# The four taps of a convolution spread over four ticks instead of two

**Profile.** One profiled execution on the slowest core, in us unless ns is written; L12 is line 12 of the kernel. 1 busy time (PEld: TensorE's weight loads), 2 busy tenths in 40 slices (PEclk: granted clock), 3 DMA queues, 4 the chain that ended last, 5 costly groups with the idle time before them and its releaser, 6 DMA issues.

```text
span 3129.4 us, 39035 instructions
## 1 busy us (share of the span) xinstructions
PE 2528.7 (81%) x11946; PEld 1155.9 (37%) x11946; DVE 2181.7 (70%) x5587; ACT 683.9 (22%) x2500; POOL 2022.9 (65%) x2133
## 2 busy tenths in 40 slices
PE   7985888878987788877988788877988788877666
PEld 4561353234423353334423353334423353332101
DVE  2437877688757877688757877687757877687553
ACT  3211222112312232112311232122311232111111
POOL 0015667766776677766776667766776667766775
PEclk9987999878988899879997899878987889877666
DMA  7058999999999999999999999999999999999998
GB/s 260 16 176 326 419 398 419 419 419 384 412 418 419 419 395 412 419 415 399 407 413 419 415 389 410 419 419 393 408 413 419 415 387 411 419 419 393 413 420 357
DMA packets 340269, 1212.72 MB, mean 388 GB/s; under 512 B 41096, under 2 KB 41744, under 8 KB 340064
## 3 DMA queue, kind: packets, MB, share of 16 engines
q0 software_dynamic: 304128, 1107.43, 87.9%
q1 hardware_dynamic: 35936, 102.80, 8.5%
HBM read 1205.21 MB, written 4.87 MB: 387 GB/s over the span
## 4 chain that ended last, share of the span: by engine, by line
PE 34%; DMA 31%; DVE 15%; issue 11%; POOL 7%; ACT 2%; POOLq 0%; SPq 0%; DVEq 0%; ACTq 0%
DMA ring<-peer_v,idxv 20%; PE bank L526 18%; PE acc L526 14%; DMA ring<-peer_u,idx 11%; POOL ring L502 7%; DVE ring L1903 6%; PE xcur L526 1%; DVE xc L1626 1%; ACT coefv L1054 1%; DVE kw L1547 1%; DVE topi L1549 1%; DVE tops L1548 0%; DVE tops L1546 0%; DVE topi L1550 0%; DVE idxv L1605 0%
## 5 line engine op out<-in xcount | busy, mean ns | idle before, releaser
L526 PE MATMUL acc<-ring,wv 128*32 128x512 f32 x4224 | 1268.5, 711 | 525.9 <-DMA ring<-peer_v,idxv 381.9
L1903 DVE SCALAR_TENSOR_TENSOR ring<-ring,xcur 128x1024 f32<-128x1024 f32 x1056 | 1283.2, 1219 | 571.2 <-DMA ring<-peer_u,idx 558.8
L502 POOL DMA_INDIRECT ring<-peer_u,idx x1056 | 1017.7, 964 | 636.7 <-issue 469.0
L502 POOL DMA_INDIRECT ring<-peer_v,idxv x1024 | 971.6, 949 | 440.4 <-issue 253.7
L526 PEld LDWEIGHTS acc<-ring,wv 128*32 128x32 f32 x4224 | 170.7, 116 | 1174.9 <-DMA ring<-peer_v,idxv 854.8
L526 PEld LDWEIGHTS bank<-xT,win 128*128 128x128 f32 (+1 forms) x2304 | 270.6, 186 | 105.6 <-issue 97.6
L526 PE MATMUL bank<-xT,win 128*128 128x128 f32 (+1 forms) x2304 | 303.6, 287 | 3.5 <-ACT xT L1054 2.6
L1054 ACT ACTIVATE wv<-rep,coefv 128x32 f32<-128x32 f32 x1024 | 258.6, 312 | 54.8 <-PE acc L526 53.2
L526 PEld LDWEIGHTS bank<-xT,qk 128*128 128x128 f32 x1024 | 151.8, 235 | 86.4 <-issue 86.4
L526 PE MATMUL bank<-xT,qk 128*128 128x128 f32 x1024 | 164.4, 326 | 0.0
L526 PEld LDWEIGHTS bank<-xT,t 128*128 128x128 f32 x1024 | 122.5, 196 | 52.0 <-issue 52.0
(11 more groups left out here) (327 smaller groups left out, 2247.1 us busy)
## 6 DMA issues: line engine op xcount, KB each, us to landing
qk<-wq SPq DMA_DIRECT2D x64, 512.0 KB
t<-wq SPq DMA_DIRECT2D x64, 512.0 KB, 6.6
ring<-peer_u,idx POOLq DMA_INDIRECT x1056, 7.7
ring<-peer_v,idxv POOLq DMA_INDIRECT x1024, 7.4
win<-w_in SPq DMA_DIRECT2D x6, 2048.0 KB, 13.3
ring<-wq SPq DMA_DIRECT2D x16, 512.0 KB, 4.7
xn<-x_prompt SPq DMA_DIRECT2D x8, 512.0 KB, 6.9
wout<-w_out SPq DMA_DIRECT2D x1, 4096.0 KB, 20.2
```

What stands on the lines that cost most here:

```text
L502: pool.indirect_dma_start(out=ring[:, slot, :], out_offset=None, in_=(peer_u, peer_v)[which], in_offset=bass.IndirectOffsetOnAxis(ap=rows_ ...
L526: return nc.tensor.matmul(out, lhsT, rhs, start=start, stop=stop)
L1903: stt(row, row, 1.0, xcur[:, :], ALU.mult, ALU.mult, accum_out=dots[:, column(b, e):column(b, e) + 1]).then_inc(s_dot, 1)
```

**Starting point.**

- median of 3 runs: 3140.22 us (3137.27 to 3148.39)
- profiled execution: 3131.3 us, span 3129.4 us
- TensorE / VectorE / GpSimd / ScalarE busy: 81% / 70% / 65% / 22%
- DMA: 387 GB/s over the span; about 419 GB/s in most of its 40 slices
- the dots (L1903), 1056: 1283.2 us busy, 1.22 us each
- the blocks' taps (L1624 and L1626), 32 and 96 instructions: 8.9 us and 27.3 us busy
- VectorE idle ahead of the first tap, until `xl`: 24.7 us, 8 times

**Task.**

```python
def causal_conv(xl, hist, w, b):
    T = xl.shape[1]
    full = jnp.concatenate([hist.astype(xl.dtype), xl], axis=1)
    out = full[:, 0:T] * w[0]
    for j in range(1, CONV_W):
        out = out + full[:, j:j + T] * w[j]
    return out + b, full[:, -(CONV_W - 1):]
...
        act = jax.nn.gelu(jnp.einsum('td,thkd->thk', xb, u_tab[e]).astype(jnp.float32)) * gate
        return jnp.einsum('thk,thkd->td', act.astype(xb.dtype), v_tab[e])
```

**Change tried.** Before, `conv` does two taps per call, at ticks 44 and 45. After, it does one tap per call, at ticks 43 to 46, with the wait for `xl` in the first of them. The copy that keeps the last three columns of `xl` for the next block moves from tick 46 to 47. The same instructions are issued, for the first pass and for the blocks.

```diff
-T_CONV = 44
+T_CONV = 43
...
             def conv(src, out, n, at):
 
-                for j in range(CONV_W // 2 * at, CONV_W // 2 * at + CONV_W // 2):
-                    for f in range(FT):
-                        row = src[:, f, j:j + n]
-                        if j == 0:
-                            last = ts(out[:, f, 0:n], row, cw[:, f, 0:1], vec[:, convb][:, f:f + 1], ALU.mult, ALU.add)
-                        else:
-                            last = stt(out[:, f, 0:n], row, cw[:, f, j:j + 1], out[:, f, 0:n], ALU.mult, ALU.add)
-                    if j < CONV_W - 1:
-                        link(last)
+                for f in range(FT):
+                    row = src[:, f, at:at + n]
+                    if at == 0:
+                        last = ts(out[:, f, 0:n], row, cw[:, f, 0:1], vec[:, convb][:, f:f + 1], ALU.mult, ALU.add)
+                    else:
+                        last = stt(out[:, f, 0:n], row, cw[:, f, at:at + 1], out[:, f, 0:n], ALU.mult, ALU.add)
+                if at < CONV_W - 1:
+                    link(last)
                 return last
...
             def mixer(w, tick):
-                if tick in (T_CONV, T_CONV + 1):
+                if T_CONV <= tick < T_CONV + CONV_W:
 
                     if tick == T_CONV:
                         dve.wait_ge(s_xl, streams_before(w) + 1)
                     last = conv(xl, xc, P, tick - T_CONV)
-                    if tick == T_CONV + 1:
+                    if tick == T_CONV + CONV_W - 1:
                         last.then_inc(s_xc, 1)
-                if tick == T_CONV + 2:
+                if tick == T_CONV + CONV_W:
                     dve.wait_ge(s_xc, streams_before(w) + 1)
                     link(dve.tensor_copy(xl[:, :, 0:CONV_W - 1], xl[:, :, P:P + CONV_W - 1]))
```

**After the run.** Slower: a run takes 0.86% more time than it did.

Timed again side by side, the kernel before took 3137.2 us (median of 7 runs, 3124.66 to 3148.39) and the changed one 3159.41 us (7 runs, 3154.82 to 3175.15): ratio 1.0086, interval 1.0058 to 1.0115. The change makes the kernel slower by 0.9%, about 22 us by the medians. The profiled execution of after took 3166.85 us, so it lies 7 us above its median; its span is 3164.9 us, 35.5 us over the one before.

What follows compares the result with a forecast made beforehand. The row gathers were taken to bound the kernel, at about 419 GB/s in most slices; 7 blocks x 1.1 us gave 8 us, half of it taken as 4 us, hence 3144 us, range 3131 to 3158 us.

Steps and rivals of the forecast that it cites:

- no work is removed: In seven of eight blocks, where VectorE convolves between expert dots: the same work stays; size none.
- `xl` comes no sooner: At the first tap's wait: nothing ahead of `xl` is moved, so its data still come at 783.75 us.
- the dot of tick 44 falls behind the wait: VectorE at the wait for `xl`: a dot of about 1.15 us moves behind it, ending near 786.1 instead of 780.8 us.
- the dot of tick 47: VectorE behind the taps: this dot was claimed to end about 1.1 us later.
- the gate rows come about 1.1 us later: VectorE's gate rows behind the dot of tick 47: claimed about 1.1 us later.
- the slot of the late dot of tick 44 is mostly hidden: Ring slot for the U row five ticks on: 5.3 us delay mostly hidden, gather issued only at 787.17 us after a TensorE sum.
- TensorE's wait for the gate rows grows from 0.81 to about 1.9 us: TensorE waiting for VectorE's gate rows: its wait of 0.81 us was claimed to become about 1.9 us.
- rows already gathered would absorb about half of a delay of 1.1 us per block: Later gathers, with some microseconds of rows in flight: about half of 1.1 us absorbed, leaving 4 us over 7 blocks.
- The upper bound of 8 us: Whole kernel: 7 blocks x 1.1 us, 8 us if all of the delay reaches the end.
- The rival: Tap run of 2.31 us broken up: gathers spared 1.8 us per block, 13 us faster, about 3127 us; over 0.3% faster 0.09.

**Why the prediction was wrong.**

Main cause of the outcome (0.9% slower, 3159.41 against 3137.2 us): the convolution's first tap, begun one tick sooner, puts one dot product behind the wait for `xl`; the gate rows come 1.4 us later, TensorE waits 1.5 to 1.7 instead of 0.4 to 0.9 us for them, and in five of seven blocks its granted clock then falls to 1.2 of 2.4 GHz. In four of them a burst of 2.03 us then takes 3.76 us, TensorE's next sum of expert rows (that of tick 50) ends 21 instead of 16.9 us behind `xl`, and a gather stands some 3 us for the ring slot which that sum frees; in the block that was followed closely the transfers fall from 418 to 324 GB/s for 15 us. With TensorE kept busy by six idle matmuls during that wait and nothing else undone, the clock held in all seven blocks and the loss shrank from 0.86% to 0.31%. The rest fits a second, smaller cost, read from the traces and not shown by a run of its own: the dots of ticks 48 and 49 free their slots 1.4 us later, and the two gathers that take these slots stand 1.2 us more per block, 8.6 us in all.

Point by point:

- That no work is removed, that `xl` comes no sooner for it, and that the dot of tick 44 falls behind the wait: right. That dot was to end 2.4 us behind `xl` and did; the dot of tick 47 was to be 1.1 us later and was 1.0 us later.
- That the gate rows come about 1.1 us later: near, 1.4 us. The copy of `xl`'s last columns, moved from tick 46 to 47, stood ahead of the rows before too, but took 0.41 us there in place of 0.17.
- That the slot of the late dot of tick 44 is mostly hidden, because the gather that wants it waited for TensorE anyway: right. That gather is issued 3.4 us behind `xl` in both kernels, and with the gate rows made late by 1.4 us of idle VectorE work, in the kernel before, and the slot free as early as before, the kernel was as slow (ratio 1.0075). The slots of the later dots are another matter (next point).
- That TensorE's wait for the gate rows grows from 0.81 to about 1.9 us, and that rows already gathered would absorb about half of a delay of 1.1 us per block, which left 4 us in all: this is the step that failed, in both of its halves. The wait was near enough (1.54 us, with another 0.99 us new in front of it), but it was priced at its own length, and its real price was in the clock behind it: the sum of tick 50 came some 4.3 us later in the four blocks where the clock stayed low through the burst, and 1.4 us later where it held. Nor is absorption to be seen: the gathers of the slots of ticks 48 and 49 stood 1.2 us longer in every block. The upper bound of 8 us, 1.1 us for each of seven blocks, had no room for the clock; it is close to what is left with the clock held up, 0.31% or about 8 us by the medians (3148.73 against 3140.68).
- The kernel's own profile before had the sign: some 20 us ahead of the wait for the gate rows, after a 2.38 us wait of TensorE for VectorE, a stretch of 5 us had a granted clock of 0.74, and 16 projection matmuls took 2.96 instead of 2.05 us.
- The rival, that smoother dots would spare the gathers a stand of 1.8 us per block: it did not happen. That stand was 1.82 us with the change too. The spreading alone, begun at the old tick, took 3144.38 us, ratio 1.002 (0.9999 to 1.0042).

What stays open: whether those two gathers are the whole of the remaining 0.31%, as no run moved the dots of ticks 48 and 49 alone. With the clock held up at tick 49 there were still some 6.8 us of half clock between 30 and 80 us behind `xl` in every block (0 to 3.4 us before), and what that costs was not tried by itself. With the spreading alone there were 3.4 to 6.9 us of it in every block too, and that kernel's 0.2% cannot be told from nothing, so a large cost is unlikely. Why the clock falls in some blocks and holds in others, behind equal waits, stays open too.

**What to carry to other kernels.**

Moving an instruction ahead in an engine's order gains nothing if it waits for data that come no sooner; everything written behind it, though ready, moves behind the wait (here one dot, from 2.9 us ahead of `xl` to 2.4 us behind it). When such a delay reaches TensorE as a wait between short bursts, price the bursts behind the wait at the half clock too (here 1.7 us more for a burst of 2 us), as one of the possible outcomes: here the clock fell behind some waits of a length and held behind others of the same. And follow each buffer slot that a delayed instruction frees to the transfer that takes it next. A cheap test of what the clock costs is to fill TensorE's wait with idle matmuls, no longer than the wait, and see how much time comes back.

**What the runs showed of the hardware.**

The length of the wait does not decide alone whether the clock falls. With the change, waits of 1.54 to 1.64 us were followed by a fall in blocks 3 to 6, one of 1.72 us by a later and shorter one in block 7, and waits of 1.55 us in blocks 1 and 2 by none; with only the earlier start, waits of 1.16 us were followed by one in three blocks and by none in three others; with the rows made late by idle VectorE work, waits of 2.0 and 2.1 us in two blocks were not. Once fallen, the clock stayed at 1.2 GHz for 3.4 or 6.8 us in each of these places. The Trainium skill says, in "TensorE: Matmul & The Clock Gate", section "A second HAM failure mode: psum-queue depth-cycling", that in one kernel small idle times, coming often between groups of matmuls, made the clock swing. These runs agree in so far as waits of only 1.16 us were followed by a fall, though not each time.

And an idle matmul is not free: ten of 128x128 in f32 (two records each in the timeline) took 2.50 us, six 1.60 us, about a quarter of a microsecond each.
